# Expert weights as whole rows of 16 KB per partition, a quarter of the contraction per slot, and the combine behind the up products

**Trace summary.** One profiled execution on the slowest core, in us unless ns is written; L12 is line 12 of the kernel. 1 busy time (PEld: TensorE's weight loads), 2 busy tenths in 40 slices (PEclk: granted clock), 3 DMA queues, 4 the chain that ended last, 5 costly groups with the idle time before them and its releaser, 6 DMA issues.

```text
span 1355.4 us, 18014 instructions
## 1 busy us (share of the span) xinstructions
PE 1198.5 (88%) x7632; PEld 621.6 (46%) x7632; DVE 385.0 (28%) x563; ACT 224.0 (17%) x293; POOL 81.1 (6%) x69
## 2 busy tenths in 40 slices
PE   5988999999899988888888888888888888888887
PEld 5977999998333333323233233332233333333333
DVE  5775694464311121111111111111111111111122
ACT  4342543434200000000000000000000000000023
POOL 1051730001000000000000000000000000000000
PEclk8998999999999999999999999999999999999999
DMA  9435455558699999999999999999999999999990
GB/s 316 168 123 201 142 187 172 178 180 340 253 401 409 410 409 410 410 410 409 410 410 410 410 409 410 410 410 409 410 410 410 410 409 410 410 410 409 409 380 31
DMA packets 137099, 464.99 MB, mean 343 GB/s; under 512 B 5136, under 2 KB 14640, under 8 KB 136976
## 3 DMA queue, kind: packets, MB, share of 16 engines
q1 hardware_dynamic: 135040, 462.45, 87.3%
q10 hardware_dynamic: 2032, 2.15, 0.6%
HBM read 463.54 MB, written 1.05 MB: 343 GB/s over the span
## 4 chain that ended last, share of the span: by engine, by line
PE 43%; DMA 38%; SPq 14%; DVE 3%; ACT 1%; issue 1%; DVEq 0%; ACTq 0%
DMA ring<-in_w_gate_up_dram 38%; SPq L413 14%; PE bank L1377 10%; PE bank L1183 7%; PE bank L1184 7%; PE bank L1185 7%; PE bank L1413 6%; PE bank L1438 2%; PE bank L1330 1%; PE bank L1339 1%; DVE w_lo L886 1%; PE bank L1252 1%; ACT arena L790 0%; PE bank L1399 0%; PE bank L1286 0%
## 5 line engine op out<-in xcount | busy, mean ns | idle before, releaser
L1377 PE MATMUL bank<-ring,arena 128*64 128x512 f32 x1792 | 406.0, 596 | 80.6 <-DMA ring<-in_w_gate_up_dram 80.5
L1377 PEld LDWEIGHTS bank<-ring,arena 128*64 128x64 f32 x1792 | 121.4, 136 | 339.6 <-issue 198.0
L1413 PE MATMUL bank<-ring,arena 128*64 128x512 f32 x1024 | 225.3, 592 | 0.0
L1183 PE MATMUL bank<-h_hi,w_hi 128*128 128x256 f32 x448 | 128.7, 287 | 5.7 <-DVE w_lo L886 5.7
L1413 PEld LDWEIGHTS bank<-ring,arena 128*64 128x64 f32 x1024 | 72.5, 136 | 131.3 <-issue 111.5
L1185 PE MATMUL bank<-h_hi,w_lo 128*128 128x256 f32 x448 | 127.7, 285 | 0.0
L1184 PE MATMUL bank<-h_lo,w_hi 128*128 128x256 f32 x448 | 127.7, 285 | 0.0
L886 DVE TENSOR_TENSOR w_lo<-ring,w_hi 128x2048 fp32r<-128x2048 f32 x48 | 113.3, 2402 | 41.6 <-ACT w_hi L652 41.5
L1088 DVE TENSOR_SCALAR arena<-bank 128x512 f32<-128x512 f32 x32 | 22.1, 692 | 358.1 <-PE bank L1377 358.1
L652 ACT CAST w_hi<-ring 128x2048 fp32r<-128x2048 f32 x48 | 89.0, 1904 | 67.8 <-PE bank L1185 54.4
L1093 DVE TENSOR_SCALAR arena<-bank 128x512 f32<-128x512 f32 x32 | 22.1, 692 | 256.7 <-PE bank L1377 256.7
(11 more groups left out here) (181 smaller groups left out, 1026.2 us busy)
## 6 DMA issues: line engine op xcount, KB each, us to landing
ring<-in_w_gate_up_dram SPq DMA_DIRECT2D x112, 2048.0 KB, 23.7
ring<-in_w_down_dram SPq DMA_DIRECT2D x64, 2048.0 KB, 23.8
ring<-in_w_in_dram SPq DMA_DIRECT2D x18, 2048.0 KB, 7.9
odd_slot<-in_w_gate_up_dram SPq DMA_DIRECT2D x16, 2048.0 KB, 23.3
ring<-in_w_ret_o_dram SPq DMA_DIRECT2D x4, 2048.0 KB, 8.6
ring<-in_w_out_dram SPq DMA_DIRECT2D x2, 2048.0 KB, 8.3
ring<-in_w_ple_gate_dram SPq DMA_DIRECT2D x2, 2048.0 KB, 24.5
xs<-in_x_dram SPq DMA_DIRECT2D x2, 512.0 KB, 4.1
```

The lines of the kernel that those rows point to most:

```text
L1183: nc.tensor.matmul(dst, s_hi, m_hi, start=(k == 0), stop=False)
L1377: last = nc.tensor.matmul(dst[CAP * h:CAP * h + CAP, :], XT[:, 4 * c + k, :], w[:, k, HALF * h:HALF * h + HALF], start=False, stop=(c == 1 ...
L1413: last = nc.tensor.matmul(bank[3][CAP * h:CAP * h + CAP, :], aT[:, k, c, :], w[:, k, HALF * h:HALF * h + HALF], start=False, stop=(c == 1 ...
```

**Timings so far.**

| | us |
|---|---|
| median of 3 runs | 1356.46 |
| lowest and highest run | 1355.27, 1357.86 |
| span of the profiled execution | 1355.4 |
| TensorE busy | 1198.5 (88%) |
| VectorE busy | 385.0 (28%) |
| ScalarE busy | 224.0 (17%) |
| GpSimd busy | 81.1 (6%) |
| read from HBM | 463.54 MB, 343 GB/s over the span |

**Reference program.**

```python
h2 = _rmsnorm(x, g_ffn[i]).reshape(b * s, d)
# each token goes to the 4 experts with the largest logits
xb = h_pad[tok]                            # the expert's tokens, width 1024
gu = xb @ w_gate_up[e] + b_gate_up[e]      # [1024, 2048]
glu, lin = gu[:, :D_FF], gu[:, D_FF:]
glu = jnp.minimum(glu, SWIGLU_LIMIT)
lin = jnp.clip(lin, -SWIGLU_LIMIT, SWIGLU_LIMIT)
act = glu * jax.nn.sigmoid(SWIGLU_ALPHA * glu) * (lin + 1.0)
y = act @ w_down[e] + b_down[e]            # [1024, 1024]
x = x + sum_over_experts(weight * y)
u = _rmsnorm(x, g_ple[i])
x = x + jax.nn.sigmoid(u @ w_ple_gate[i]) * (p[i] @ w_ple[i])
```

**Change tried.** The contraction index is dealt out to the partitions in another way. `w_up_v` and `w_down_v` view the weights so that partition p of half c holds the four rows 512c + 4p to 512c + 4p + 3, which lie one behind the other in memory. A slot takes two whole rows of `w_gate_up` per partition (a quarter of the contraction, all 2048 columns), or four whole rows of `w_down`: 16 KB in one run either way, with 32 KB from one partition's run to the next in `w_gate_up` and 16 KB in `w_down`. The weights of the last gate, `w_pg_v`, are loaded likewise, a half of the contraction in each of two loads in place of half the columns.

- On TensorE, an item begins with the biases of both halves; then each of slots 0 to 3 gives products into both banks. The combine follows behind slot 3.
- VectorE takes both halves when all of the up products are done (`up_done`): `g7`, `l7`, `gs`, `act`.
- What meets the weights is put in the same order of features: the gather reads every fourth column of `parts` (8 bytes apart), the transposes of `act` and `xs` every fourth column (16 bytes apart), and the gains come from a new tile `g_by_row`, filled by two small DMAs that ScalarE issues at its start (runs of 16 bytes).
- In the last gate the first of the four products waits for the second load after four of its eight matmuls.

The number and size of the loads, their slots and SP's waits keep their places.

```diff
+    w_pg_v = w_ple_gate[0].rearrange("(c p j) n -> c p (j n)", c=2, p=P)
+    w_up_v = w_gate_up[0].rearrange("e (c p j) n -> e c p (j n)", c=2, p=P)
+    w_down_v = w_down[0].rearrange("e (c p j) n -> e c p (j n)", c=2, p=P)
...
-                rows = slice(HALF * (n % 2), HALF * (n % 2) + HALF)
-                cols = slice(FF * (n // 2), FF * (n // 2) + FF)
-                src = w_gate_up[0, bass.ds(e, 1), rows, cols] if n < 4 else w_down[0, bass.ds(e, 1), rows, :]
-                sp.dma_start(slot.rearrange("p (k n) -> p k n", k=4),
-                             src.rearrange("a (k p) n -> p (a k) n", p=P)).then_inc(done, 16)
+                src = (w_up_v[bass.ds(e, 1), n // 2, :, SLOT * (n % 2):SLOT * (n % 2) + SLOT] if n < 4
+                       else w_down_v[bass.ds(e, 1), n - 4, :, :])
+                sp.dma_start(slot, src.rearrange("a p c -> p (a c)")).then_inc(done, 16)
...
+            for n, g in enumerate((g_ffn, g_ple)):
+                a.dma_start(g_by_row[:, n, :].rearrange("p (c j) -> p c j", c=2),
+                            g[0].rearrange("(c p j) -> p c j", c=2, j=4)).then_inc(g_by_row_in, 16)
...
-                                        vec[:, 2, :].unsqueeze(2).to_broadcast([P, KT, CAP]),
+                                        g_by_row[:, 0, :].unsqueeze(2).to_broadcast([P, KT, CAP]),
...
+            parts_by_row = parts.rearrange("p c t (h q j) -> p (c t) h q j", h=2, j=4)
...
-                                                    parts[:, c, t, P * k:P * k + P], hot[:, t, :],
+                                                    parts_by_row[:, TT * c + t, k // 4, :, k % 4], hot[:, t, :],
...
+                for c in range(4):
+                    w = (odd_slot[:] if odd and c == 0 else ring[:, c, :]).rearrange("p (k n) -> p k n", k=2)
...
+                    for k in range(2):
+                        for n in range(2):
+                            for h in range(2):
+                                col = FF * n + HALF * h
+                                last = nc.tensor.matmul(bank[n][CAP * h:CAP * h + CAP, :], XT[:, 2 * c + k, :],
+                                                        w[:, k, col:col + HALF],
+                                                        start=False, stop=(c == 3 and k == 1))
+                    last.then_inc(slot_used[c], 1)
 
                 pe.wait_ge(y_ready, i + 1)
                 pe.wait_ge(CT_ready, i + 1)
                 combine(False)
-                up(2, bank[1])
...
+                act_by_row = act.rearrange("s (q j) -> s q j", j=4)
                 for j in range(4):
-                    last = nc.tensor.transpose(bank[0][:, P * j:P * j + P], act[:, P * j:P * j + P], ident[:])
+                    last = nc.tensor.transpose(bank[0][:, P * j:P * j + P], act_by_row[:, :, j], ident[:])
...
-                    col = P * (4 * c + k)
-                    last = nc.tensor.transpose(bank[4 + n][:, P * k:P * k + P], xs[:, t, col:col + P], ident[:])
+                    last = nc.tensor.transpose(bank[4 + n][:, P * k:P * k + P], xs_by_row[:, t, c, :, k],
+                                               ident[:])
```

More of the change, by code:

```diff
@@ L164, in build_kernel @@
         vec = sb("vec", [P, 4, KT])
+        g_by_row = sb("g_by_row", [P, 2, KT])
         brow = sb("brow", [P, NE])
@@ L260, in build_kernel @@
         router_in = sem("router_in")
+        g_by_row_in = sem("g_by_row_in")
         bgu_in = sem("bgu_in")
@@ L310, in build_kernel @@
         items_ready = sem("items_ready")
-        slot_used = [sem(n) for n in ("glu_half", "glu_done", "lin_half", "lin_done", "down_half", "down_done")]
-        glu_done, lin_done, down_done = slot_used[1], slot_used[3], slot_used[5]
+        slot_used = [sem(n) for n in ("up_quarter", "up_half", "up_most", "up_done", "down_half", "down_done")]
+        up_done, down_done = slot_used[3], slot_used[5]
         hot_ready = sem("hot_ready")
@@ L466, in _ @@
                 sp.wait_ge(slot_used[n], end)
-                sp.dma_start(ring[:, n, :].rearrange("p (k n) -> p k n", k=KT),
-                             w_pg_v[:, :, HALF * n:HALF * n + HALF]).then_inc(loaded[n], 16)
+                sp.dma_start(ring[:, n, :], w_pg_v[n]).then_inc(loaded[n], 16)
             for n in range(4):
@@ L1062, in _ @@
             dve.wait_ge(gathered, 1)
+            dve.wait_ge(g_by_row_in, 32)
             take_gathered()
@@ L1085, in _ @@
                 one_hot(nxt & (NE - 1), nxt >> 5)
-                dve.wait_ge(glu_done, i + 1)
+                dve.wait_ge(up_done, i + 1)
                 nc.vector.tensor_scalar(g7, bank[0][:], LIMIT, None, ALU.min).then_inc(g7_ready, 1)
+                nc.vector.tensor_scalar(l7, bank[1][:], LIMIT, -LIMIT, ALU.min, ALU.max).then_inc(l7_ready, 1)
                 dve.wait_ge(sig_ready, i + 1)
                 nc.vector.tensor_tensor(gs, g7, gs, ALU.mult).then_inc(gs_ready, 1)
-                dve.wait_ge(lin_done, i + 1)
-                nc.vector.tensor_scalar(l7, bank[1][:], LIMIT, -LIMIT, ALU.min, ALU.max).then_inc(l7_ready, 1)
                 dve.wait_ge(gs_ready, i + 1)
@@ L1113, in _ @@
                 dve.wait_ge(uT_done, n + 1)
-                scaled(uT[:, 4 * c:4 * c + 4, P * t:P * t + P], bank[4 + n], 3, c).then_inc(uT_ready, 1)
+                nc.vector.tensor_tensor(uT[:, 4 * c:4 * c + 4, P * t:P * t + P],
+                                        bank[4 + n][:].rearrange("p (k s) -> p k s", k=4),
+                                        g_by_row[:, 1, 4 * c:4 * c + 4].unsqueeze(2).to_broadcast([P, 4, P]),
+                                        ALU.mult).then_inc(uT_ready, 1)
             for t in range(TT):
@@ L1358, in item @@
             def item(i, odd):
[L1360 to L1380, removed]
@@ L1382, in item @@
                 pe.wait_ge(XT_ready, i + 1)
                 pe.wait_ge(bsel_ready, i + 1)
-                up(0, bank[0])
+                for n in range(2):
+                    for h in range(2):
+                        nc.tensor.matmul(bank[n][CAP * h:CAP * h + CAP, :], bsel[0:96, :],
+                                         bias_parts[:, FF * n + HALF * h:FF * n + HALF * (h + 1)],
+                                         start=True, stop=False)
+                for c in range(4):
+                    w = (odd_slot[:] if odd and c == 0 else ring[:, c, :]).rearrange("p (k n) -> p k n", k=2)
+                    if c > 0:
+                        pe.wait_ge(loaded[c], 16 * (item_loads(c) + 1) + 16 * i)
+                    elif odd:
+                        pe.wait_ge(loaded_odd, 8 * i + 8)
+                    else:
+                        pe.wait_ge(loaded[0], even_loaded(i))
+                    for k in range(2):
+                        for n in range(2):
+                            for h in range(2):
+                                col = FF * n + HALF * h
[3 more added lines that the diff above has]
+                    last.then_inc(slot_used[c], 1)
@@ L1422, in _ @@
             combine(True)
+            xs_by_row = xs[:].rearrange("p t (c q j) -> p t c q j", c=2, j=4)
             for n in range(4):
@@ L1434, in _ @@
                 pe.wait_ge(uT_ready, 2 * t + 2)
-                pe.wait_ge(loaded[h], even_loaded(end) if h == 0 else 16 * (item_loads(h) + 1) + 16 * end)
-                w = ring[:, h, :].rearrange("p (k n) -> p k n", k=KT)
                 for k in range(KT):
-                    last = nc.tensor.matmul(bank[n][:], uT[:, k, P * t:P * t + P], w[:, k, :],
+                    if n == 0 and k % 4 == 0:
+                        pe.wait_ge(loaded[k // 4], even_loaded(end) if k == 0
+                                   else 16 * (item_loads(1) + 1) + 16 * end)
+                    col = D * (k % 4) + HALF * h
+                    last = nc.tensor.matmul(bank[n][:], uT[:, k, P * t:P * t + P],
+                                            ring[:, k // 4, col:col + HALF],
                                             start=(k == 0), stop=(k == KT - 1))
```

1 line of the change is left out of this document (removed).

**After the run.** Faster: a run takes 2.8% less time than it did.

| kernel | median us | range | runs |
|---|---|---|---|
| before | 1356.38 | 1355.27 to 1357.86 | 4 |
| changed | 1318.08 | 1317.2 to 1318.58 | 4 |

The changed kernel takes 0.9717 of the time before (95% interval 0.9705 to 0.9729): 38.3 us less. The forecast was 1321 us in a range of 1307 to 1347.

A forecast was written before the change was run, and what follows sets the result against it. The prediction took the expert stage to be bound by transfers. Its terms, -36.8 (shorter loads, less the moved combine) + 0.6 (strided loads) + 0.5 (start) = -35.7 us, gave a 1319.7 us span and a 1321 us median, range 1307 to 1347.

The forecast's parts named there:

- What bounds the kernel: Expert stage: bound by transfers, 30.72 us an item against TensorE's 26.49, so 4.2 us of slack on TensorE.
- The number of loads: Unbroken row from item 1's slot 4 to the last item's slot 3: 180 loads, starting where it did before.
- The price of a row: Expert loads: 9 ns a row per engine on a straight line; 24 rows fewer save 0.215 us, 4.905 us a load.
- only a part of the cost goes: Rival on expert loads, from burst onsets: 4.2 ns a row, 24 rows save 0.10 us a load, 1341 us; chance 12%.
- From slot 3 to the end of down: Last item: down ends 15.85 us after slot 3 lands, 36.8 us earlier than before; the moved combine gives back 1.9.
- The activations: VectorE's chain after all up products: about 3.0 us, covered by TensorE's 3.69 us of combine, transposes and gather; cost nothing.
- Strided weight loads: Gather taken as free; +0.2 us per four f32 transposes on a path (item 0, last item, residual): +0.6 us.
- Start: Kernel start: ScalarE's two added DMAs with runs of 16 bytes cost between 0 and 1 us, taken as +0.5.
- The whole: Whole kernel: -36.8 + 0.6 + 0.5 = -35.7 us; with no gain only the costs stay, +1.9 + 1.1 = +3.0.
- no gain: Rival: runs cut at 4 KB or rate held by something else; only the costs stay, 1359.5 us; chance 7%.
- worse service for long runs: Rival: long runs from rows 32 KB apart are served worse; at 388 GB/s +51 us, 1411 us; chance 7%.
- a bound on TensorE: Rival: strided loads no longer overlap, an item takes TensorE 30.28 us, 1366 us; chance 6%.

The follow-up runs named there:

- the combine early: Changed kernel with the combine put back between slots 1 and 2: 1318.37 us; again, 1317.32 us against 1317.38 for the changed kernel on the same chip.
- the kernel with 4 KB runs: Changed kernel with each expert load cut into two transfers of 1 MB with 4 KB runs: 1360.07 us, 1.003 of the kernel before.

**Why the prediction was right.**

**What bounds the kernel.** Right. The rate of the transfers sets the pace in both kernels: an item takes TensorE 26.6 us now, the transfers 29.4, and it still waits 2.3 us an item for them. I had said 4.2 before and 2.9 now, which is the slack between the two times; the waits of the view are 3.6 and 2.3, smaller by 0.6 in both, and fall by the 1.3 us that I had said.

**The number of loads.** Right: 180 loads x 0.227 = 40.9 us, and slot 3 landed 40.84 us earlier. The runs support it more firmly than that one pair of executions: two thirds of the 180 loads kept at 4 KB leave a third of the gain. SP issued item 1's slot 4 at 374.69 in place of 374.31, which is about the 0.4 us that the two gathers ahead of it now take longer.

**The price of a row.** Mechanism right, the size a little low: 9.0 ns from the rows of before, 9.4 to 9.6 measured between the kernels with runs of 4, 8 and 16 KB. It makes 2.2 us of the 2.7 by which the forecast was high. The straight line held two steps beyond the last point it was drawn through, and at 32 KB it goes on, with 6 to 9 ns. At no rows it ends at an estimated 4.893 - 8 x 0.0096 = 4.816 us a load, where the prediction had 4.835 from its own slope. The rival that only a part of the cost goes rested on the onset of bursts, and fell; over 361 to 365 us the changed kernel moves 446 GB/s in one execution and 422 in another, so such a short stretch can't tell two row lengths apart and should not have carried a rival.

**From slot 3 to the end of down.** Forecast 15.85 us, measured 16.14: the gather's 0.20 and the transposes' 0.08 more (the prediction has the transposes in another term). The combine's 1.9 us at the end was confirmed by itself: 1.91 us in the chain, and 0.5 to 3.1 us in the runs.

**The activations.** Right. VectorE's chain in one item of the changed kernel, from the first clamp to the fused product, and TensorE's transposes of its result:

```profile
1028.57 0.69 DVE L1093 TENSOR_SCALAR arena<-bank 128x512 f32<-128x512 f32 x1 [18.50 <-PE bank L1387]
...
1030.68 0.69 DVE L1099 SCALAR_TENSOR_TENSOR arena<-arena 128x512 f32<-128x512 f32 x1
...
1032.24 0.72 PE L1405 MATMUL bank<-ident,arena 128*128 128x128 f32 x4
```

It takes 2.8 us (1031.37 - 1028.57) and ends 0.9 us before TensorE comes to the transposes. With the cover taken away (the combine early) 0.95 us showed, where 1.1 was expected.

**Strided weight loads.** The gather's term was set at zero and is 0.20 us at each of three places; the four f32 transposes went from 0.49 to 0.57, +0.08 in place of +0.2, and at the residual nothing moved. Together 0.8 us where 0.6 stood: two errors that cancel. What the Trainium skill says (SBUF — State Buffer, "Door 1: The DMA port swizzle", on lines of 16 bytes) the trace bears out only in part: two hits per line did not keep full speed (118 ns against 98), and one hit per line cost much more (171 ns). The weight loads of the activations' transposes, f32 columns 4 and then 16 bytes apart, before and changed:

```profile
L1399 PEld LDWEIGHTS bank<-ident,arena x128: 137/140/143, 369.0 to 1306.2; 128*128 128x128 f32 x128
```

```profile
L1405 PEld LDWEIGHTS bank<-ident,arena x128: 197/212/218, 369.3 to 1267.5; 128*128 128x128 f32 x128
```

With one hit per line they rose by 72 ns, as much as the gather's from 98 to 171, but a group of four transposes by only 0.08 us. Each f32 product beside them is recorded with 273 ns before and 285 now, longer than the load; that it covers the load is likely and not tested.

**Start.** Forecast +0.5, and no cost to be seen: the vector rows landed at 6.89 us, 0.2 us earlier than before, and the first gather began at 348.78 us against 348.73. It begins between 345.4 and 348.0 us in the other profiles of kernels with the changed first part, so 0.5 us could not be told at that point.

**The whole.** The forecast of the change without its gain was +3.0 us; the kernel with 4 KB runs showed +3.7 (2.7 to 5.3). The rivals of no gain, of worse service for long runs and of a bound on TensorE are all excluded by the rates above and by the waits that remain.

**What to carry to other kernels.**

When transfers are back to back, read their time per load in stretches that differ in row length, and draw the line: its slope is the price of a row, and it tells what longer rows are worth before they are written. Changing which features a partition holds makes rows longer without moving a byte more, as long as everything that meets the weights follows; the price is its strided reads where they stand on the path, 0.8 us in all here. Work moved out of a wait costs nothing in the middle of such a stage, as long as an item stays under its transfers, and its full length once at the end.

**What the runs showed of the hardware.**

A row costs some 9 ns per DMA engine beside its bytes: 8.8 and 9.5 ns between rows of 4, 2 and 1 KB by the earlier trace rows, 9.4 and 9.6 between 4, 8 and 16 KB, 6 to 9 at 32 KB. A run of 16 or 32 KB goes as one packet.

How long SP sits in the issue of a load depends on its rows once loads are back to back. The issues of the gate-up loads, before and changed (minimum, median, maximum in ns):

```profile
L413 SPq DMA_DIRECT2D ring<-in_w_gate_up_dram x112: 367/4777/8293, 303.7 to 1277.1; - x112
```

```profile
L416 SPq DMA_DIRECT2D ring<-in_w_gate_up_dram x112: 327/333/432, 302.6 to 1234.3; - x112
```

With 32 rows per engine SP sat 4.8 us in a typical issue, with 16 rows 0.54 and with 8 rows 0.33. It isn't 32 rows alone: the shortest of the 32-row issues took 0.37 us, and the loads of `w_in` in the first part, with runs of 2 KB and so 64 rows per engine, took 0.37 us each too. The jump between 32 and 16 rows would fit a queue that holds a limited number of rows, but no run here shows such a limit. The 14% that SP held in the chain of before were these long issues, and they went. The gain doesn't hang on them, since with 16 rows they had gone as well and the rate stood at 422 GB/s, on the line. Whether another kernel, whose SP has more to do, would lose by them, no run here shows.

The granted clock fell in the kernel with the combine early: 0.98 over 500 to 1000 us, where the changed kernel has 1.00. In 6 of 17 items the stretch behind TensorE's two close gaps (0.95 us before the activations' transposes, 0.75 us behind them) ran at half the clock, 1.2 GHz:

```profile
500.00:1000.00 500.00, 466.69 (x2832) 179.13 (x2829) 77.23 (x171) 35.07 (x68) 0.00 (x0) 0.98 1.01 429
...
514.00:516.00 2.00, 2.00 (x8) 0.61 (x6) 0.00 (x0) 0.00 (x0) 0.00 (x0) 0.50 1.04 442
```

The 32 down products, 7.04 us elsewhere, took 8.74 in such an item. The kernel before has longer gaps in total (0.89, 0.75, 1.22 and 1.46 us in one item) and stays at 1.00, so the sum of the gaps doesn't decide; what does is left open. The rate stayed at 429 GB/s, so the transfers hid it here, but six such items take TensorE 10.2 us more, and with 4.1 us of waits left in 500 it is close to being the bound.
